# Mean squares summed between a product's chunks, four more low parts on Pool, and later sums of the decays

## What was changed

Mean squares: in front of the feed-forward norms tiles 0 to 5 are now summed behind the second, third and fourth chunk of the mixer's last product, and tiles 6 and 7 behind the first of the eight steps of the unscaled unit (before: all eight behind the second step). In front of the second mixer's norm tiles 0 to 5 are summed between the last six outputs of the feed-forward part, and tiles 6 and 7 behind the first step of the mixer's first product. The bank is held from the first sum to the last. Low parts: the first four chunks of each feed-forward part of the second block get theirs from Pool, behind its sums of the gates. Values: VectorE scales the values and small columns (`values_scaled`) in the middle of the mixer's norm, at tile 4, instead of behind it. Decays: their sums on TensorE, and what follows on the other engines, come two turns of the weave later.

```diff
--- before.py
+++ after.py
@@ -325,7 +325,7 @@
 
         def on_pool(c):
 
-            return moe_at <= c < moe_at + NH or any(m <= c < m + 22 for m in mixer_at)
+            return moe_at <= c < moe_at + NH or any(m <= c < m + 22 or m + 30 <= c < m + 34 for m in mixer_at)
 
         class Turn:
 
@@ -669,18 +669,21 @@
                                 ins.then_inc(*ffn.pe.up(("in", f, u, i)))
                         if k == 3:
                             ins.then_inc(*w_used.up(c))
-                        if u == 0 and kk == 1:
-                            mean_squares(ri, range(KT))
+                        if u == 0 and kk == 0:
+                            mean_squares(ri, (6, 7))
                 ffn.pe.same(("in", f, u, 3), w_used.at(c))
 
             def mean_squares(ri, tiles_k):
                 t0 = from_token[1] if ri == 3 else 0
-                bank = PB.take(pe, ("ms", ri), (rms.act, ("sd", ri))) if tiles_k[0] == 0 else PB.of(("ms", ri))
+                if tiles_k[0] == 0:
+                    PB.take(pe, ("ms", ri), (rms.act, ("sd", ri)), keep=True)
+                bank = PB.of(("ms", ri))
                 for k in tiles_k:
                     pe.wait_ge(*rms.act.at(("square", ri, k)))
                     ins = mm(bank[:, 0:T2 - t0], C("mean"), q3[:, k, t0:T2], k == 0, k == KT - 1)
                     if k == KT - 1:
                         ins.then_inc(*rms.pe.up(("ms", ri)))
+                        PB.give(("ms", ri))
 
             def ffn_in(f, steps, x_low, g0, t0, t1):
 
@@ -724,6 +727,8 @@
                                       kk == 0, kk == FT - 1)
                         ins.then_inc(*w_used.up(c))
                         ffn.pe.same(("out", f, g), w_used.at(c))
+                    if f == 2 and g >= 2:
+                        mean_squares(2, [g - 2])
 
             def fox_projections():
                 for k in range(KT):
@@ -921,8 +926,8 @@
                         pj.pe.same(("bv", L, 2), w_used.at(c))
                     if L == 0:
                         mean_squares(0, [k])
-                    elif k == 1:
-                        mean_squares(2, range(KT))
+                    elif k == 0:
+                        mean_squares(2, (6, 7))
                 bank = PB.take(pe, ("root cols", L), (pj.dve, ("root cols", L)))
                 pe.wait_ge(*rms.dve.at(("root", 2 * L)))
                 for i, (t0, _) in enumerate(tiles):
@@ -973,8 +978,8 @@
                            True).then_inc(*steps.pe.up((name, "spread", L, i)))
 
                 def scalars():
-                    yield
-                    yield
+                    for _ in range(4):
+                        yield
                     bank = PB.take(pe, ("decays", L), (sc_.dve, ("gk", L)), (sc_.act, ("gl", L)), keep=True)
                     b3 = bank[:, 0:96].rearrange("p (t n) -> p t n", t=3)
                     pe.wait_ge(*sc_.dve.at(("g", L)))
@@ -1264,6 +1269,8 @@
                     run(product([2 * c, 2 * c + 1], y_, from_token[L], T2, tail.pe, lambda key: ("mixed", L, key),
                                 lambda key: (tail.dve, ("h", L, key)),
                                 (lambda k: tail.dve.at(("y low", L, k))) if c == 0 else None))
+                    if c > 0:
+                        mean_squares(2 * L + 1, (2 * c - 2, 2 * c - 1))
 
             for k in (0, 4):
                 pe.wait_ge(*mem.dve.at(("low", k)))
@@ -1687,9 +1694,8 @@
                     f(sa, sa, ACT.Exp, scale=-1.0).then_inc(*sc_.act.up())
                     act.wait_ge(*sc_.act.last())
                     f(sa, sa, ACT.Ln, bias=1.0).then_inc(*sc_.act.up(("ln", L)))
-                    yield
-                    yield
-                    yield
+                    for _ in range(5):
+                        yield
                     act.wait_ge(*sc_.dve.at(("gk", L)))
                     b3 = PB.of(("decays", L))[:, 0:96].rearrange("p (t n) -> p t n", t=3)
                     f(gl, b3[:, :, 16:20], ACT.Exp).then_inc(*sc_.act.up(("gl", L)))
@@ -2386,6 +2392,21 @@
                 stt(uL[:, k, t0:T2], hX[:, k, t0:T2], C(g, i + k, 1), uH[:, k, t0:T2].bitcast(F32), ALU.mult,
                     ALU.subtract).then_inc(*rms.dve.up(("u low", ri, k)))
 
+            def values_scaled(L):
+                dve.e.memset(sml[:, 0, :], 0.0).then_inc(*pj.dve.up())
+                dve.wait_ge(*pj.pe.at(("root cols", L)))
+                for i, (t0, t1) in enumerate(tiles):
+                    n = t1 - t0
+                    ins = copy(root_cols[0:n, i:i + 1], PB.of(("root cols", L))[0:n, i:i + 1])
+                ins.then_inc(*pj.dve.up(("root cols", L)))
+                dve.wait_ge(*pj.dve.last())
+                for i, (t0, t1) in enumerate(tiles):
+                    n = t1 - t0
+                    bank, root = PB.of(("bv", L, i)), root_cols[0:n, i:i + 1]
+                    dve.wait_ge(*pj.pe.at(("bv", L, i)))
+                    ts(sml[0:n, i, :], bank[0:n, 128:144], root, ALU.mult)
+                    ts(vv[0:n, i, :], bank[0:n, 0:128], root, ALU.mult).then_inc(*pj.dve.up(("bv", L, i)))
+
             def rms_norm(ri):
                 g, i = ("norm_mix", "norm_ffn")[ri % 2], ri // 2 * 8
                 t0 = from_token[1] if ri == 3 else 0
@@ -2400,6 +2421,8 @@
                         dve.wait_ge(*rms.act.at(("high", ri, k - 1)))
                         rest(nL[:, k - 1, t0:T2], r3[:, k - 1, t0:T2], nH[:, k - 1, t0:T2]).then_inc(
                             *rms.dve.up(("low", ri, k - 1)))
+                    if ri % 2 == 0 and k == 4:
+                        values_scaled(ri // 2)
 
             def mixer(L):
                 done = set()
@@ -2411,21 +2434,7 @@
                 def per_tile(x):
                     return x.unsqueeze(1).to_broadcast([128, 3, 4])
 
-                dve.e.memset(sml[:, 0, :], 0.0).then_inc(*pj.dve.up())
                 take()
-                dve.wait_ge(*pj.dve.last())
-                dve.wait_ge(*pj.pe.at(("root cols", L)))
-                for i, (t0, t1) in enumerate(tiles):
-                    n = t1 - t0
-                    ins = copy(root_cols[0:n, i:i + 1], PB.of(("root cols", L))[0:n, i:i + 1])
-                ins.then_inc(*pj.dve.up(("root cols", L)))
-                dve.wait_ge(*pj.dve.last())
-                for i, (t0, t1) in enumerate(tiles):
-                    n = t1 - t0
-                    bank, root = PB.of(("bv", L, i)), root_cols[0:n, i:i + 1]
-                    dve.wait_ge(*pj.pe.at(("bv", L, i)))
-                    ts(sml[0:n, i, :], bank[0:n, 128:144], root, ALU.mult)
-                    ts(vv[0:n, i, :], bank[0:n, 0:128], root, ALU.mult).then_inc(*pj.dve.up(("bv", L, i)))
 
                 def projections():
                     def pair(c, evacuate):
@@ -2891,7 +2900,7 @@
 
                 def delta(t):
                     if t == 0:
-                        yield from turns(4)
+                        yield from turns(6)
                     yield from until("k")
                     if t == 2:
                         yield
@@ -2934,6 +2943,8 @@
                     t0 = from_token[L]
                     pool.e.tensor_tensor(gate[:, g, t0:T2], gate[:, g, t0:T2], gate[:, 8 + g, t0:T2], ALU.add).then_inc(
                         *tail.pool.up(("y", L, g)))
+                for c in range(mixer_at[L] + 30, mixer_at[L] + 34):
+                    low(c).then_inc(*w_low_pool.up(c))
 
         def sync_program(sp):
             def chunk(c):
```

## The computation

```python
def rms_norm(x, g):
    xf = x.astype(jnp.float32)
    y = xf * lax.rsqrt(jnp.mean(xf * xf, axis=-1, keepdims=True) + EPS)
    return (y * g.astype(jnp.float32)).astype(x.dtype)

def gated_deltanet(q, k, v, z, a, b, conv_w, a_log, dt_bias, norm_g):
    ...
    g = -jnp.exp(a_log.astype(f32)) * jax.nn.softplus(a.astype(f32) + dt_bias.astype(f32))
    beta = jax.nn.sigmoid(b.astype(f32))
    ...
    gcum = jnp.cumsum(gch, axis=-1)
    ...

def conv_gated_mlp(n, w_up, conv_w, w_down):
    gate, up = jnp.split(n @ w_up, 2, axis=-1)
    gate = causal_dwconv(gate, conv_w)
    return (jax.nn.silu(gate) * up) @ w_down

    # second block: D_MODEL = 1024, D_FF_2 = 2816, DEPTH = 2
    for l in range(DEPTH):
        n = rms_norm(h, norm_mix[l])
        h = h + hybrid_mixer(n, ...)
        n = rms_norm(h, norm_ffn[l])
        h = h + conv_gated_mlp(n, w_up[l], conv_ffn[l], w_down[l])
```

## Baseline

| | before |
|---|---|
| time, median of 3 runs | 2483.37 us (2483.3 to 2485.43) |
| the profiled execution's own time | 2489.15 us |
| its span in the profile | 2487.4 us |
| TensorE matmul busy | 2305.1 us, 93% of the span |
| VectorE busy | 1687.3 us, 68% |
| ScalarE busy | 1320.2 us, 53% |
| Pool busy | 306.5 us, 12% |
| granted TensorE clock, mean | 0.957 |

### Its profile

How to read it: one execution, slowest core, us unless ns; L and a number is a source line. 1 busy time by engine, 2 the same in 40 slices (tenths; PEclk the granted TensorE clock), 3 DMA queues, 4 the chain that set the end, 5 groups by cost and what they waited for, 6 DMA issues and landing times.

```text
span 2487.4 us, 35630 instructions
## 1 busy us (share of the span) xinstructions
PE 2305.1 (93%) x15020; PEld 2064.0 (83%) x15020; DVE 1687.3 (68%) x2277; ACT 1320.2 (53%) x1642; POOL 306.5 (12%) x243
## 2 busy tenths in 40 slices
PE   6889989889999999999998889799899889899999
PEld 6679989578887888888876779689899779789999
DVE  5655544548888888898897565846775574846774
ACT  4554434447777777776776543444444543344442
POOL 0100000220000000000002243330000443340000
PEclk9899998989999999999999889899999889899999
DMA  7325444039999999999997211234445312244444
GB/s 239 102 99 186 164 162 144 27 105 361 349 340 344 350 350 339 363 346 327 361 348 265 68 52 57 80 119 153 150 156 171 117 52 69 71 133 160 157 163 149
DMA packets 162374, 481.78 MB, mean 194 GB/s; under 512 B 8992, under 2 KB 102304, under 8 KB 130976
## 3 DMA queue, kind: packets, MB, share of 16 engines
q1 hardware_dynamic: 162208, 479.43, 55.3%
HBM read 478.35 MB, written 1.05 MB: 193 GB/s over the span
## 4 chain that ended last, share of the span: by engine, by line
PE 82%; DVE 10%; ACT 4%; issue 1%; DMA 1%; SPq 1%; POOL 1%; DVEq 0%; ACTq 0%
PE pb L483 81%; PE pb L491 2%; DVE TM L1911 1%; ACT wH L1315 1%; DVE W L1905 1%; DVE rX L1905 1%; DVE W L1896 1%; DVE ringL L1896 1%; DVE rX L1896 1%; ACT rX L1312 1%; DVE TM L1896 1%; DVE sm L2039 0%; DVE sm L2704 0%; DVE nL L1896 0%; DMA ring<-w_swa 0%
## 5 line engine op out<-in xcount | busy, mean ns | idle before, releaser
L1896 DVE TENSOR_TENSOR ringL<-ring,wH 128x2048 fp32r<-128x2048 f32 (+2 forms) x420 | 928.2, 2212 | 354.1 <-ACT wH L1315 353.8
L1315 ACT ACTIVATE wH<-ring 128x2048 fp32r<-128x2048 f32 (+2 forms) x467 | 865.8, 1857 | 448.7 <-PE pb L483 415.6
L483 PE MATMUL pb<-nH,wH 128*128 128x272 f32 (+2 forms) x1992 | 600.8, 302 | 41.5 <-DVE nL L1896 25.1
L483 PE MATMUL pb<-nL,wH 128*128 128x272 f32 (+2 forms) x1992 | 581.7, 292 | 0.0
L483 PE MATMUL pb<-nH,ringL 128*128 128x272 f32 (+2 forms) x1992 | 579.7, 291 | 0.0
L483 PEld LDWEIGHTS pb<-nH,wH 128*128 128x128 f32 x1992 | 391.4, 196 | 53.9 <-issue 51.0
L2830 POOL TENSOR_TENSOR ringL<-ring,wH 128x512 fp32r<-128x512 f32 (+1 forms) x161 | 234.3, 1483 | 1410.1 <-ACT wH L1315 1410.1
L483 PEld LDWEIGHTS pb<-nL,wH 128*128 128x128 f32 x1992 | 391.4, 196 | 2.0
L483 PEld LDWEIGHTS pb<-nH,ringL 128*128 128x128 f32 x1992 | 391.6, 197 | 0.0
L483 PE MATMUL pb<-wH,xgH 128*128 128x512 f32 x704 | 283.9, 403 | 0.0
L483 PE MATMUL pb<-wH,xgL 128*128 128x512 f32 x704 | 279.9, 398 | 0.0
(11 more groups left out here) (294 smaller groups left out, 3439.8 us busy)
## 6 DMA issues: line engine op xcount, KB each, us to landing
ring<-w_exp_in SPq DMA_DIRECT2D x176, 1024.0 KB, 4.9
ring<-w_exp_out SPq DMA_DIRECT2D x88, 1024.0 KB, 5.0
ring<-w_up SPq DMA_DIRECT2D x44, 1024.0 KB, 4.9
ring<-w_in SPq DMA_DIRECT2D x28, 1024.0 KB, 5.1
ring<-w_ffn_in SPq DMA_DIRECT2D x22, 1024.0 KB, 4.9
ring<-w_down SPq DMA_DIRECT2D x32, 704.0 KB, 4.0
ring<-w_out SPq DMA_DIRECT2D x16, 1024.0 KB, 5.2
ring<-w_gate SPq DMA_DIRECT2D x16, 1024.0 KB, 5.5
```

The costliest lines, as they stand in the source:

```text
L483: return pe.e.matmul(out, lhsT, rhs, start=start, stop=stop, **kw)
L1315: return act.e.activation(out, x, ACT.Copy, **kw)
L1896: return dve.e.tensor_tensor(out, x, y, op)
```

## A guess before measuring

The changed part was taken as bound by TensorE, idle only where a norm's chain has not delivered. 5 us at feed-forward entries plus 4 us at mixer entries, off 2483.4, gave 2474.5 us, range 2468 to 2481.

## Measured

The edit hardly moved the run time (-0.48%).

| | before | after |
|---|---|---|
| time, median | 2484.84 us (2483.3 to 2485.43, 5 runs) | 2472.46 us (2469.91 to 2476.12, 5 runs) |
| ratio after / before | | 0.9952, 95% interval 0.9937 to 0.9966 |
| span of the profiled execution | 2487.4 us | 2470.6 us |
| matmul busy / Pool busy | 2305.1 / 306.5 us | 2303.0 / 342.7 us |
| granted TensorE clock | 0.957 | 0.959 |

The change makes the kernel faster by 12.4 us, 0.5%. TensorE executes the same number of matmuls (15020); the difference is idle time and some clock.

What follows compares the result with a forecast made beforehand.

Steps and rivals of the forecast that it cites:

- 5 at the two feed-forward entries: At the two feed-forward entries: each TensorE wait of 8 us becomes about 5.5, 2 x 2.5 = 5 us off.
- 4 at the two mixers' entries: At the entries of both mixers: 2 us off for each, 4 us in all.
- 2 us for each mixer's entry: At each mixer's entry: some 3 us of projection fill the decays' wait, later low parts cost some; 2 us off.
- The values scaled inside the norm were to cost part of the gain: At the mixer entries: scaling inside the norm delays the low parts of tiles 4 to 7 by about 1.7 us.
- Two turns were priced at 3 us: At the mixer entries: decays' products two turns later put some 3 us of projection into each TensorE wait.
- The root was to come 0.8 us earlier: At feed-forward entries: six mean squares move ahead; last tile's square and table load end last, about 0.8 us gain.
- The low parts on Pool: At feed-forward entries: VectorE's two low parts, 4.50 us, go to Pool; TensorE still waits for Pool's first one.
- The mean squares in front of the second mixer were to win nothing: Before the second mixer: earlier mean squares win nothing, since the last square rules there again.
- The strongest way to the other side: At feed-forward entries: Pool's two late subtractions block VectorE, 2 x 2 x 4.5 us lost, about 2489 us; slower 0.06.
- 13 us won: In the strongest way to the other side: the gain set against the loss of 2 x 2 x 4.5 us.

Runs made afterwards that it cites:

- the kernel with both mixer parts: The kernel before, with only the values scaled inside the norm and the decays' sums two turns later: 2475.98 us, ratio 0.9967.

## Afterwards

### Why the forecast was right in its direction and range, and too small in the mixers

The forecast was 9 us off: 5 at the two feed-forward entries and 4 at the two mixers' entries, 2474.5 us. Measured were 12.4 us off, 2484.84 to 2472.46. The gain was missed by 3.4 us and the time itself by 2.0 only, because the forecast started from 2483.4 us and the kernel before measured 1.5 us more beside the changed one; that much is luck.

**The main cause of the gain is the delay of the decays' sums.** TensorE reached these small products long before VectorE and ScalarE had the decays, and idled 3.8 us in the first mixer and 7.6 us in the second. Two further turns of the weave in front of them put 24 matmuls of projections into each wait. With this delay as the only edit the kernel took 2477.07 us against 2484.29, 7.2 us less where the whole change brings 12.4, and the entries of the two mixers (from the first product to the first root of the key norm) fell from 46.9 to 41.6 us and from 42.6 to 39.3.

**The step that missed: 2 us for each mixer's entry.** The forecast priced the two turns of projections at 3 us and took off part of it, because scaling the values inside the norm delays the low parts. The whole change brought 4.6 us at the first entry and 3.0 at the second. Two terms were off.

- *The values scaled inside the norm were to cost part of the gain.* Alone, this edit took 2483.06 us against 2484.29, ratio 0.9997 (0.9987 to 1.0006). It does delay the low parts, and TensorE waits up to 1.2 us for them, but in front of a wait that then shrinks (3.8 to 2.5 us in the first mixer, 7.6 to 5.3 in the second). Added to the delay of the sums it changed the second entry by 0.1 us (39.3 to 39.4) and the first by 0.7 (41.6 to 42.3), which is within the 1.4 us by which that entry differs among kernels alike there; whether it costs a little in the first mixer stays open. It does not gain: the sum of 4.25 us that it takes out of Pool's way was still held up (4.31 us) in the kernel with the delay alone, which had the full gain.
- *Two turns were priced at 3 us, what 24 matmuls take at the full clock.* In the second mixer that is right (3.3 us with the delay alone). In the first one it is worth more, which the pieces of that entry show, from the mixer's first product to the decays, through their 12 small products, the matmuls up to the key norm, and its wait: before 28.2 + 2.1 + 13.2 + 3.4 = 46.9 us, after 29.5 + 1.4 + 7.8 + 3.6 = 42.3. The third piece has 84 matmuls before and 60 after. 24 matmuls at the full clock are 3.0 us, yet it fell by 5.4. Before, TensorE came out of its 3.8 us of idleness at the lower clock, as the timelines show, first of the kernel before, then of the one after:

```profile
1395.11 2.20 PE L483 MATMUL pb<-sm,pk 128*128 128x4 f32 x12 [3.80 <-DVE sm L1911]
1397.24 0.59 PE L483 MATMUL pb<-nH,wH 128*128 128x272 f32 x1
1397.63 0.43 PE L483 MATMUL pb<-nL,wH 128*128 128x272 f32 x1
1397.86 0.43 PE L483 MATMUL pb<-nH,ringL 128*128 128x272 f32 x1
...
1394.80 1.48 PE L483 MATMUL pb<-sm,pk 128*128 128x4 f32 x12
1396.21 0.39 PE L483 MATMUL pb<-nH,wH 128*128 128x272 f32 x1
1396.45 0.29 PE L483 MATMUL pb<-nL,wH 128*128 128x272 f32 x1
1396.57 0.30 PE L483 MATMUL pb<-nH,ringL 128*128 128x272 f32 x1
```

  The starts stand 0.23 us apart before and 0.12 to 0.13 after. The matmuls at the lower rate are about as many (35 of 108 before, 32 after); but in the kernel after all of them lie ahead of the decays, where TensorE had time, and the clock is back at 1392.9 us, before the decays are due. Before, 5.4 us of them (1397.2 to 1402.6) lay behind the wait, on the path. In the windows 1395 to 1414 us of before and 1395 to 1408 of after the granted clock was 0.79 and 0.94. The other kernels agree: in the four that idle 2.5 to 3.8 us at the first mixer's decays (the kernel before, and it with only the low parts on Pool, only the earlier mean squares, or only the scaled values), 18 to 22 matmuls behind the wait start 0.23 us apart; in the four that have the delay and idle 0.4 us or less there, at most one does. In the second mixer, where a wait stays in either kernel (7.6 and 2.7 us), such matmuls stand behind it before and after, so the moved ones save little more than their 3 us. The Trainium skill says of this, in "TensorE: Matmul & The Clock Gate", "What's actually happening", that the array's clock goes between 1.2 and 2.4 GHz by how busy TensorE has lately been; the two spacings here are near that ratio, 1.8 to 1.

**The feed-forward entries came out as forecast in sum, with the shares otherwise.** TensorE's two waits there are 16.3 us together (the forecast wrote "16.3 us, once at each entry", but reckoned with 8 each). Each was to become about 5.5; they are 5.3 and 5.6 us. Two parts make the gain.

- *The root was to come 0.8 us earlier, with the last square and the table load ending last.* The mechanism is right: in the kernel after, the root follows the table load without a wait. The size was off at the first entry: counted from the start of the product in front, the root came 30.98 - 29.49 = 1.5 us earlier there and 29.58 - 28.70 = 0.9 us at the second. Before, it had waited 3.84 us for the eight products; not all of that is won, since the last square itself comes 2.4 us later (27.66 us behind the product's start for 25.21). With the mean squares' new places alone (2480.85 us against 2484.48) the waits were 6.6 and 6.8.
- *The low parts on Pool.* With them alone (2480.92 us) the waits were 6.5 and 6.6, so they are worth as much, 1.6 to 1.7 us of the 4.50 that VectorE is spared at each entry. The rest does not come through because Pool's subtraction of the third chunk, behind ScalarE's high part, now ends last, as forecast: TensorE went on 0.25 us behind its end at both entries of that kernel and at the second of the changed one. At the first entry of the changed kernel VectorE's convolution, held up by Pool, ended last and cost 0.4 us more. With Pool's work cut in quarters, which freed VectorE, TensorE waited 5.8 us for Pool.

Apart the two parts took 3.1 and 3.2 us off the two waits, together 2.8 and 2.6. A part of the loss is in the rows: beside the mixer's last product Pool's first two subtractions hold VectorE up for 4.6 us each, the last square comes 0.7 and 0.9 us later than with the mean squares' new places alone, and the root 0.1 and 0.4 us later. The 5.4 us won in all are near the forecast's 5 partly by this: a larger gain from the root, less what the two parts lose together.

**The mean squares in front of the second mixer were to win nothing; they won 0.8 us.** With them alone, the wait at that mixer's decays was 6.8 us for 7.6. The root there does follow the last square and the table load, but it had waited 2.9 us for the products before, and the six that moved ahead lengthen the half in front by 2.7.

**The strongest way to the other side did not come.** It was that Pool's whole-chunk subtractions hold up VectorE so long at each feed-forward entry that 18 us are lost. (Its 13 us won are not the forecast's own 9; with 9 that sum would give 2492 us and not 2489.) Pool does hold VectorE up (one step of 0.36 us took 4.17), but once TensorE resumes it has the next unit to work on, 96 matmuls or 12 us at 0.125 each, while VectorE catches up, and the rest of that half of the feed-forward part kept its length (123.1 and 122.8 us).

What stays open is why the rest of the first mixer takes 283 us in some profiled executions and 287 to 288 in others. In the profiled execution of before it held one wait of 7.5 us behind the top-k, where the kernel after had 2.7 us; but the kernel with both mixer parts had such a wait of 6.4 us in its second mixer, whose rest took 279.3 us as in the kernel before, so the wait alone does not explain it. Pool's subtractions beside VectorE's selection are in all of them, and which one they meet seems to differ; this was not tried. By medians the parts add up to 3.6 + 3.6 + 8.5 = 15.7 us against 12.4 for the whole, whose interval is 8.4 to 15.7.

### What to carry to other kernels

Where engines run woven strands in a fixed order, look for small products that TensorE reaches early: moving them behind work that is ready costs nothing as long as nobody needs them soon, and is worth the moved matmuls at the rate at which they would run behind the idle time, which may be the lower clock. An auxiliary piece of work that was moved into the shadow of a wait neither cost nor gained anything that the times could tell here. Before a step is moved to a slower engine, see when that engine's result is due, and what the slower engine holds up meanwhile: here its result, and not the work taken off the faster engine, set the new wait. And where a profile names the last instruction before a wait ended, see whether it wrote or freed anything that was waited for.

### What the runs showed of the hardware

One Pool `TENSOR_TENSOR` of 128 x 2048 in SBUF took 4.5 to 4.8 us, and these instructions of VectorE, with all their operands in SBUF, stood still beside it: a 128 x 12 sum for 4.25 us, a `TENSOR_SCALAR` with one tile as input for 4.17. A `TENSOR_TENSOR` of `hX` and a PSUM bank, at 1927.83 us in the kernel after, took its usual 0.44 us while Pool's subtraction ran (1925.73 to 1930.31). With Pool's work in quarters the `TENSOR_SCALAR` took 0.89 us, and the pairs of `SCALAR_TENSOR_TENSOR` beside it 1.92 and 2.80. The Trainium skill, "SBUF — State Buffer", section "SBUF: two separate sides", tells of a pair of SBUF ports that VectorE and GpSimd share by an exclusive lock, held by whichever started first for the whole of its instruction. The traces agree in each case told so far.

Not every instruction of VectorE that works in SBUF alone is held. The top-k's `MATCH_REPLACE8` took its usual 0.41 us while Pool subtracted, here in the kernel with both mixer parts:

```profile
2135.29 5.62 POOL L2832 TENSOR_TENSOR ringL<-ring,wH 128x512 fp32r<-128x512 f32 x4 [12.49 <-ACT wH L1315]
...
2135.50 0.41 DVE L2709 MATCH_REPLACE8 W<-sm,extra 128x256 f32<-128x256 f32 x1
```

The price of cutting the holder up was new to me: Pool's eight quarters took 13.22 us where two whole chunks took 9.35. One 128 x 512 subtraction alone took 1.27 us (at 1962.88 us in the kernel before), so cutting by itself would make about 10.2 us of it (my estimate, 8 x 1.27); the rest comes from the two engines taking turns.
